# Expert weights laid out with eight (four) successive matrix rows per partition

**Profile.** One profiled execution on the slowest core, in us unless ns is written; L12 is line 12 of the kernel. 1 busy time (PEld: TensorE's weight loads), 2 busy tenths in 40 slices (PEclk: granted clock), 3 DMA queues, 4 the chain that ended last, 5 costly groups with the idle time before them and its releaser, 6 DMA issues.

```text
span 3072.4 us, 22162 instructions
## 1 busy us (share of the span) xinstructions
PE 2348.8 (76%) x7872; PEld 1223.7 (40%) x7872; DVE 1228.8 (40%) x2947; ACT 460.2 (15%) x1077; POOL 1087.9 (35%) x1059
## 2 busy tenths in 40 slices
PE   4524668867977767977776777899977869999996
PEld 1322234323533423434332333378754734443432
DVE  3466552785234695244784444410022130000001
ACT  1201231111131111131111111110121001111110
POOL 0004434777454677454677777500000000000000
PEclk8666889987988988989989998899955879999998
DMA  5016848999977999977999999734400239999994
GB/s 186 31 67 263 301 164 303 378 360 396 361 295 269 382 350 391 374 282 287 374 356 387 409 407 407 315 131 144 159 34 0 89 120 392 393 394 394 393 395 168
DMA packets 299570, 867.99 MB, mean 283 GB/s; under 512 B 24368, under 2 KB 26928, under 8 KB 299456
## 3 DMA queue, kind: packets, MB, share of 16 engines
q0 software_dynamic: 147456, 536.94, 45.9%
q1 hardware_dynamic: 152000, 329.56, 29.3%
HBM read 865.37 MB, written 1.05 MB: 282 GB/s over the span
## 4 chain that ended last, share of the span: by engine, by line
PE 49%; DVE 19%; DMA 11%; POOL 9%; issue 5%; ACT 4%; SPq 3%; DVEq 0%; ACTq 0%
PE psum L1426 16%; PE psum L1334 11%; PE psum L1326 7%; POOL rows L533 5%; DVE rows L773 5%; DMA rows<-in_w_e_down 4%; POOL rows L524 4%; DMA rows<-in_peer_u,idx 4%; PE psum L1577 3%; PE psum L1594 3%; SPq L471 2%; DMA rows<-in_w_e_up 2%; ACT work L1038 2%; PE psum L1315 2%; ACT diag L1144 1%
## 5 line engine op out<-in xcount | busy, mean ns | idle before, releaser
L1426 PE MATMUL psum<-rows,diag 128*128 128x512 f32 x2048 | 1039.3, 663 | 393.3 <-ACT diag L1144 393.1
L1426 PEld LDWEIGHTS psum<-rows,diag 128*128 128x128 f32 x2048 | 419.3, 212 | 970.4 <-issue 969.9
L773 DVE CUSTOM_DVE_ANT_0 rows<-rows,px 128x1024 f32<-128x1024 f32 x512 | 619.5, 1225 | 396.7 <-DMA rows<-in_peer_u,idx 387.3
L533 POOL DMA_INDIRECT rows<-in_peer_v,idx x512 | 539.2, 1053 | 486.8 <-PE psum L1426 366.6
L524 POOL DMA_INDIRECT rows<-in_peer_u,idx x512 | 545.1, 1065 | 401.3 <-DVEq L555 245.6
L1334 PE MATMUL psum<-work,ring 128*128 128x256 f32 (+1 forms) x1664 | 286.1, 335 | 1.4 <-ACT work L1038 1.4
L1334 PEld LDWEIGHTS psum<-work,ring 128*128 128x128 f32 x1664 | 261.3, 194 | 31.3 <-issue 5.5
L1144 ACT ACTIVATE diag<-ident,wgt 128x128 f32<-128x128 f32 x512 | 179.1, 392 | 563.0 <-DVE wgt L781 378.7
L1577 PE MATMUL psum<-ring,work 128*64 128x512 f32 x512 | 224.6, 594 | 3.2 <-DMA rows<-in_w_e_up 3.2
L1577 PE MATMUL psum<-rows,work 128*64 128x512 f32 x512 | 224.9, 594 | 0.0
L1038 ACT ACTIVATE work<-psum 128x512 f32<-128x512 f32 (+5 forms) x179 | 93.6, 529 | 774.7 <-PE psum L1326 234.5
(11 more groups left out here) (265 smaller groups left out, 1679.3 us busy)
## 6 DMA issues: line engine op xcount, KB each, us to landing
ring<-in_w_in SPq DMA_DIRECT2D x16, 2048.0 KB, 13.0
ring<-in_w_e_gate SPq DMA_DIRECT2D x16, 2048.0 KB, 15.0
rows<-in_w_e_gate SPq DMA_DIRECT2D x16, 2048.0 KB, 20.1
ring<-in_w_e_up SPq DMA_DIRECT2D x16, 2048.0 KB, 19.1
rows<-in_w_e_up SPq DMA_DIRECT2D x16, 2048.0 KB, 19.8
ring<-in_w_e_down SPq DMA_DIRECT2D x16, 2048.0 KB, 19.3
rows<-in_w_e_down SPq DMA_DIRECT2D x16, 2048.0 KB, 19.4
ring<-in_gla_w_in SPq DMA_DIRECT2D x12, 2048.0 KB, 15.3
```

Source lines behind the costliest of these rows:

```text
L533: pool.indirect_dma_start(out=v_rows[:, n % RV, :], out_offset=None, in_=a["peer_v"][g // 2], in_offset=bass.IndirectOffsetOnAxis(ap=idx[: ...
L773: V_.tensor_tensor_reduce(out=u, in0=u, in1=px[:, g % 2, :], scale=1.0, scalar=0.0, op0=ALU.mult, op1=ALU.add, accum_out=hid[:, r:r + 1]). ...
L1426: last = mm(psum[:, 6 + c, :], diag[:, n % DIAGS, :], v_rows[:, n % RV, c * BANK:(c + 1) * BANK], start=r == 0, stop=r == P - 1)
```

**Timings so far.**

| | before |
|---|---|
| median of 3 runs | 3073.11 us (3068.12 to 3073.76) |
| the profiled execution | 3074.14 us, span 3072.4 us |
| PE busy over the span | 2348.8 us (76%) |
| DVE / ACT / POOL busy | 1228.8 / 460.2 / 1087.9 us |
| moved by DMA | 867.99 MB, mean 283 GB/s |
| loads by hardware queue q1 | 152000 packets, 329.56 MB |
| expert pairs in the trace | from 2532.55 us to 3041.55 us |

**Task.**

```python
def hier_moe(h, w_router_group, w_router_expert, w_e_gate, w_e_up, w_e_down):
    ...
    def expert_block(args):
        xb, e = args                              # rows of width 1024 that expert e is to work on
        a = xb @ w_e_gate[e]                      # w_e_gate: 32 x 1024 x 512
        u = xb @ w_e_up[e]                        # w_e_up:   32 x 1024 x 512
        return (jax.nn.silu(a) * u) @ w_e_down[e] # w_e_down: 32 x 512 x 1024
    ...
    y = jax.ops.segment_sum(y_rows * row_w[:, None], row_tok, num_segments=T)
```

**Change tried.** A matrix of 1024 rows (gate, up) was laid out so that partition p held the rows p, 128 + p, 256 + p and so on: eight rows of 2 KB from eight places. Now partition p holds the rows 8p to 8p + 7, which are 16 KB in one piece. A down matrix of 512 rows of 4 KB had four rows per partition from four places, and now has the rows 4p to 4p + 3, also 16 KB in one piece. The k-th product of a matmul's sum so covers the rows k, 8 + k, 16 + k and so on, and the other operand has to have the same rows in the same order. So the selection takes every eighth column of `hn` as its stationary operand (a step of 32 bytes), where it took 128 successive ones, and the transposes of the activations take every fourth column of `e_act` (a step of 16 bytes). The number of instructions and the bytes are the same.

```diff
@@ load_pair
-                        src = w[bass.ds(2 * i + e, 1), :, :].rearrange("e (k p) n -> p (e k) n", p=P)
+                        src = w[bass.ds(2 * i + e, 1), :, :].rearrange("e (p k) n -> p (e k) n", p=P)
                         sp.dma_start(e_slot(s), src).then_inc(e_w[s], 16)
@@ pair, on TensorE
                                 ch = 4 * q + c
-                                last = mm(psum[:, 4 + q, c * P:(c + 1) * P], hn[:, t, ch * P:(ch + 1) * P], e_P[:, t, :],
+                                last = mm(psum[:, 4 + q, c * P:(c + 1) * P], hn[:, t, ch:D:KD], e_P[:, t, :],
                                           start=t == 0, stop=t == NT - 1)
@@ pair, on TensorE
                     for j in range(F // P):
-                        last = tp(psum[:, 6, j * P:(j + 1) * P], e_act[:, j * P:(j + 1) * P], ident[:])
+                        last = tp(psum[:, 6, j * P:(j + 1) * P], e_act[:, j:F:F // P], ident[:])
```

**Predicted.** Loads were taken to bound the expert stage from the third pair (31.9 us a pair), TensorE close behind (30.39). Taking 19 us off for faster loads and nothing for the step gave 3054 us, range 3046 to 3112.

**After the run.** The edit cost 1.5% of the run time.

| | before | after |
|---|---|---|
| median of 6 runs | 3072.89 us | 3116.42 us |
| ratio after to before | | 1.0148, 95% interval 1.0129 to 1.0167 |
| span of the profiled execution | 3072.4 us | 3118.8 us |
| PE / PEld busy over the span | 2348.8 / 1223.7 us | 2413.8 / 1286.3 us |
| expert pairs in the trace | 2532.55 to 3041.55, 509.0 us | 2537.85 to 3088.02, 550.2 us |

The kernel became 1.5% slower. The expert stage holds 41.2 us of the difference of 46.4 us between the two profiled spans.

The account below looks back on a forecast made before the run.

Parts of the forecast that it names:

- The step that failed: Expert stage, selection and transposes on TensorE: stationary operand read at 32 (16) byte steps, priced at nothing in the 3054 us.
- The strongest way to the other side: Selection and transposes: strided weight loads at half speed, pair 3.9 us longer at 34.3, end about 3112 us; slower 0.32.
- The loads' gain: Expert loads in 16 KB runs instead of 2 and 4 KB: 16 to 23 us saved, 19 taken.
- the forecast's sum with no late load: Expert stage: sixteen pairs at TensorE's 30.39 us take 486.2 us, ending at 3018.8; at most 22.8 us gained.
- two pairs before the loads become the bound: Start of the expert stage: first two pairs wait for no load; from the third, loads bound at 31.9 us a pair.

**Why the prediction was wrong, and what made the kernel slower.**

**The main cause.** In the changed kernel TensorE takes the stationary operand of its selection matmuls at a step of 32 bytes, and such a weight load takes 334 ns instead of 192 ns. A selection of 32 matmuls grew from 3.57 to 7.49 us, 16 times: 62.7 us. The transposes, at 16 bytes, add 16 x 0.09 = 1.4 us. The loads by themselves gave 23.0 us, measured with the loads alone. 62.7 + 1.4 - 23.0 = 41.1 us, and sixteen pairs did grow by 41.2 us, from 509.0 to 550.2. With the selection's step alone, and the old loads, the kernel took 3118.42 us; with the loads alone it took 3054.4 us.

**The step that failed: that the stationary operand can be read at a step for nothing.** The forecast of 3054 us took 19 us off for the loads and added nothing for the step, with the remark that no row of the trace before read at one, and gave 0.56 to a faster kernel. With that price at zero its time is the one that the loads alone gave, 3054.4 us. The runs showed a price of 3.92 us a pair for the selection and 0.09 us for the transposes, and this price decided the sign: TensorE stood only 1.5 us a pair behind the loads (30.39 against 31.9 us), so whatever more than that was added to it came out in the time. A cost that no row shows, on 512 instructions of an engine that close to being the bound, should have been given at least the same chance as no cost.

**The strongest way to the other side was right as a mechanism, and the range ended too early.** It said that weight loads at half speed would make a pair 34.3 us and the sixteen pairs end 40 us later, at about 3112 us. A pair took 34.39 us, the sixteen pairs took 41.2 us longer, and the median rose by 43.5 us to 3116.42 us. The upper end of the range was put at the middle of that case, with nothing left above it. That the sums agree so well is partly luck. The extra 3.9 us a pair was given without its working; half speed would add 3.57 us for the selection and leave 0.3 us for the transposes, and the runs showed 3.92 and 0.09 us. "Half speed" also fits the matmuls' spacing better than the records of single loads: 7.49 us / 32 = 234 ns against 3.57 us / 32 = 112 ns is a factor of 2.1, while the load's own duration grew by 334 / 192 = 1.7.

**The loads' gain lay at the upper end of what was forecast.** 16 to 23 us were expected from loads at 407 to 414 GB/s or more, and 19 taken. With the loads alone the queues moved 416 GB/s, no load was waited for, the sixteen pairs took 486.0 us, and TensorE was the bound, as the forecast's sum with no late load had it (486.2 us). The forecast counted two pairs before the loads become the bound; the chain of the kernel before has three without a wait for a load, and its first such wait at 2641.19 us, in the fourth. The sum doesn't depend on it. In the changed kernel the gain is hidden behind TensorE: 12.58 MB in a pair of 34.39 us is 366 GB/s, the rate that it showed (365). With the selection's step and the old loads the rate was 366 GB/s and the sixteen pairs took 548.7 us, against 550.2 us with the long pieces. The low rate is an effect of the slow TensorE, not its cause.

**What kind of step costs.** At a step of 8 bytes a selection's weight load took 196 ns, at 16 bytes 329 ns, at 32 bytes 335 ns (medians), against 192 ns for successive columns. The Trainium skill, SBUF — State Buffer, section "Door 1: The DMA port swizzle", says that SBUF gives its full rate when at least two accesses fall into the same 16 bytes, and that crossing into another 16 bytes each time is penalized. These runs agree: with two of the columns taken in each 16 bytes a weight load took 4 ns more, with one 137 ns or more. The same place says that four float32 can be stepped for free; read as a step of four columns, which is 16 bytes, this does not hold here (329 ns).

**What to carry to other kernels.**

Before a layout is changed for longer DMA pieces, look which operand of TensorE has to be read at a step in return: here a step of 16 or 32 bytes in a float32 stationary operand doubled the time of a run of 32 matmuls with 128 columns, and in the changed kernel cost almost three times what the loads gave by themselves. The four transposes, at 16 bytes, grew only from 0.67 to 0.76 us, so the cost has to be measured for each kind of matmul. The reordering can be put where an operand is written instead: with VectorE writing the rows and activations in the new order, the same loads brought the whole kernel to 0.995 of its time before (0.9925 to 0.9974). Where two engines are within a few per cent of each other as bounds (31.9 and 30.39 us a pair here), compute first the most that the faster one can give, and then weigh every term that lands on the other, also those with no row to price them.

**What the runs showed of the hardware that had not been expected.**

- The cost of a step is not proportional to it: 196, 329 and 335 ns at 8, 16 and 32 bytes for a weight load of 128 float32 columns that takes 192 ns without a step.
- The transposes' weight loads, at a step of 16 bytes, went from 140 to 211 ns (medians): 71 ns more, where the matmuls' loads had 137 ns more at the same step. Why they lose less is not shown.
- Loads in pieces of 16 KB showed 416 GB/s at a DMA busy share of 1.00, where pieces of 2 and 4 KB showed 394 GB/s at a share of 1.04 and were waited for. TensorE set the pace at 416 GB/s, so what the long pieces could reach is open. With TensorE slowed by the step, the same traffic of 365 to 366 GB/s kept the DMA engines busy for a share of 0.88 in long pieces and 0.98 in short ones.
- VectorE's writes with a step of 512 bytes in the output took 1028 ns instead of 688 ns (128x512) and 1962 ns instead of 1285 ns (128x1024).
